# Sums over the feature blocks in RMS and layer norms: additions on GpSimd ahead of a single TensorE product

### What is the reference?

```python
def rms_norm(x, g):
    return x * rsqrt(mean(x * x, -1) + 1e-6) * g

def mixer_conv(h, conv_w, conv_b, ln_g, ln_b):
    z = h[..., :1024] * sigmoid(h[..., 1024:])
    z = depthwise_conv(z, conv_w, 31 taps) + conv_b
    return silu(layer_norm(z, ln_g, ln_b))      # mean and variance over 1024 features

for l in range(4):
    hn = rms_norm(x, pre_norm[l])
    h = hn @ w_in                               # mixer columns | memory queries | gates
    tok = mixer(h)
    mo = memory_attention(queries, rms_norm(mem, mem_norm[l]) @ w_mem_kv[l])
    br = concat(tok, mo) * silu(gate)
    x = x + rms_norm(br @ w_out, post_norm[l])
```

### What does the change do?

GpSimd adds the eight squared blocks (for the layer norm's mean the eight blocks of `z_out`) pairwise into a new buffer `total`, seven additions, and TensorE takes one product of `total` with ones. This holds for all RMS norms but the first two (the memory's and the one ahead of layer 0) and for both sums of the layer norm in layers 0 and 3. There is one `total`; the first addition of a norm waits until the product of the norm before has read it. A square now waits for the addition that has read its buffer. In the output projections all eight tiles run without products between them, and the one product comes behind the last.

```diff
+        total = sb("total", N, stack=region)
...
+        def added(k):
+            return max(k - 2, 1)
...
+            def sum_total(q, w):
+                pe.wait_ge(ms_taken, q)
+                pe.wait_ge(sq_added, 7 * (q - 1))
+                mm(ps[:, 6, 0:w], ones, total[:, 0:w], start=True, stop=True).then_inc(sums_done, 1)
...
-                    for k in range(KD):
-                        ins = mm(ps[:, 2, 0:w], ones, z_out[:, k, 0:w], start=k == 0, stop=k == KD - 1)
-                    ins.then_inc(mean_done, 1)
+                    pe.wait_ge(mean_added, 7 * (la + 1))
+                    mm(ps[:, 2, 0:w], ones, total[:, 0:w], start=True, stop=True).then_inc(mean_done, 1)
                     fill(GATES_WITHIN[l] * KD)
-                    for k in range(KD):
-                        pe.wait_ge(lsq_ready, 8 * la + k + 1)
-                        mm(ps[:, 4, 0:w], ones, sq[:, k % 2, 0:w], start=k == 0, stop=k == KD - 1).then_inc(lsq_used, 1)
+                    pe.wait_ge(lsq_added, 7 * (la + 1))
+                    mm(ps[:, 4, 0:w], ones, total[:, 0:w], start=True, stop=True).then_inc(lsq_used, 1)
...
-                sums = sum_steps(out_norm(l), w)
                 for i in range(8):
                     (rest_tile if l in PART_LAYERS else out_tile)(l, i)
-                    if i >= 2:
-                        next(sums)
-                for _ in sums:
-                    pass
+                sum_total(out_norm(l), w)
                 if l + 1 < LAYERS:
                     keys_values = filler(memory_steps(l + 2) if l < 2 else iter(()))
                     keys_values(3 * KD)
-                    sum_squares(in_norm(l + 1), WIDTH[l + 1] if l + 1 != 2 else N)
+                    sum_total(in_norm(l + 1), WIDTH[l + 1] if l + 1 != 2 else N)
                     keys_values(KD)
...
             def square(q, k, src, w):
-                if 8 * q + k >= 2:
-                    act.wait_ge(sq_used, 8 * q + k - 1)
+                if q < 2:
+                    if 8 * q + k >= 2:
+                        act.wait_ge(sq_used, 8 * q + k - 1)
+                elif k >= 2:
+                    act.wait_ge(sq_added, 7 * (q - 2) + added(k))
+                elif q == 2:
+                    act.wait_ge(sq_used, 16)
+                else:
+                    act.wait_ge(sq_added, 7 * (q - 2) - 1 + k)
                 a_.go(sq_ready, f(sq[:, k % 2, 0:w], src[:, k, 0:w], ACT.Square))
...
+            def add_square(q, k, w):
+                pool.wait_ge(sq_ready, 8 * q + k + 1)
+                if k == 1 and q > 2:
+                    pool.wait_ge(sums_done, q - 2)
+                old = sq[:, 0, 0:w] if k == 1 else total[:, 0:w]
+                g_.do(sq_added, nc.gpsimd.tensor_tensor(total[:, 0:w], old, sq[:, k % 2, 0:w], ALU.add))
...
                     for i in range(8):
...
+                        if i >= 3:
+                            add_mean(i - 2)
+                    add_mean(6)
+                    add_mean(7)
+                    for k in range(1, KD):
+                        pool.wait_ge(lsq_ready, 8 * la + k + 1)
...
+                        g_.do(lsq_added, nc.gpsimd.tensor_tensor(total[:, 0:w], old, sq[:, k % 2, 0:w], ALU.add))
...
+                        if i >= 4:
+                            add_square(out_norm(l), i - 3, w)
+                    for k in range(5, KD):
+                        add_square(out_norm(l), k, w)
+                else:
+                    add_squares(out_norm(l), w)
+                if l + 1 < LAYERS:
+                    add_squares(in_norm(l + 1), N if l + 1 == 2 else WIDTH[l + 1])
```

More of the change, by code:

```diff
@@ L327, in trunk_kernel @@
         hi_w, lo_w, hi_br, lo_br = (sem(n) for n in ("hi_w", "lo_w", "hi_br", "lo_br"))
+        sq_added, sums_done, mean_added, lsq_added = (sem(n) for n in ("sq_added", "sums_done", "mean_added", "lsq_added"))
         part_added, rest_done, logs = sem("part_added"), sem("rest_done"), sem("logs")
@@ L1221, in _ @@
                         if k >= 2:
-                            act.wait_ge(lsq_used, 8 * la + k - 1)
+                            act.wait_ge(lsq_added, 7 * la + added(k))
                         a_.do(lsq_ready, f(sq[:, k % 2, 0:w], z_out[:, k, 0:w], ACT.Square))
@@ L1425, in scale_memory, with add_squares @@
                     g_.go(mem_scaled, nc.gpsimd.tensor_scalar(memn[:, k, :], memr[:, k, :], gain[:, at:at + 1], None, ALU.mult))
+            def add_square(q, k, w):
[4 more added lines that the diff above has]
+                g_.do(sq_added, nc.gpsimd.tensor_tensor(total[:, 0:w], old, sq[:, k % 2, 0:w], ALU.add))
+            def add_squares(q, w):
+                for k in range(1, KD):
+                    add_square(q, k, w)
             scale_memory(0)
@@ L1434, in _, with add_mean @@
                     _, count, _ = CONV_TAPS[la]
+                    def add_mean(k):
+                        pool.wait_ge(conv_done, 8 * la + k + 1)
+                        if k == 1 and la:
+                            pool.wait_ge(sums_done, in_norm(l) - 1)
+                        old = z_out[:, 0, 0:w] if k == 1 else total[:, 0:w]
+                        g_.do(mean_added, nc.gpsimd.tensor_tensor(total[:, 0:w], old, z_out[:, k, 0:w], ALU.add))
                     for i in range(8):
@@ L1446, in _ @@
                             g_.do(tap_added, nc.gpsimd.tensor_tensor(to, old, new, ALU.add))
+                        if i >= 3:
+                            add_mean(i - 2)
+                    add_mean(6)
+                    add_mean(7)
+                    for k in range(1, KD):
+                        pool.wait_ge(lsq_ready, 8 * la + k + 1)
+                        if k == 1:
+                            pool.wait_ge(mean_done, la + 1)
+                        old = sq[:, 0, 0:w] if k == 1 else total[:, 0:w]
+                        g_.do(lsq_added, nc.gpsimd.tensor_tensor(total[:, 0:w], old, sq[:, k % 2, 0:w], ALU.add))
+                    pool.wait_ge(lsq_used, la + 1)
                     if l == 0:
@@ L1553, in norm @@
             def norm(q, w, k_op, kept=None):
-                dve.wait_ge(sq_used, 8 * q + 8)
+                if q < 2:
+                    dve.wait_ge(sq_used, 8 * q + 8)
+                else:
+                    dve.wait_ge(sums_done, q - 1)
                 v_.do(ms_taken, ve.tensor_scalar(rstd[:, 0:w], ps[:, 6, 0:w], 1.0 / D, RMS_EPS, ALU.mult, ALU.add))
@@ L1669, in _ @@
                         v_.do(centred, stt(v, ps[:, 2, 0:w], -1.0 / D, v, ALU.mult, ALU.add))
-                    dve.wait_ge(lsq_used, 8 * (la + 1))
+                    dve.wait_ge(lsq_used, la + 1)
                     v_.do(l_ms, ve.tensor_scalar(rstd[:, 0:w], ps[:, 4, 0:w], 1.0 / D, LN_EPS, ALU.mult, ALU.add))
```

### What does the profiler show before the change?

The page is one execution under the profiler, slowest core; times in us unless marked ns, Lnnn a source line. Parts: engine busy times, 40 slices in busy tenths (PEclk is TensorE's granted clock), DMA queues, the critical chain, the costliest instruction groups (busy, mean ns, idle before and its releaser), DMA issues.

```text
span 1668.3 us, 36359 instructions; the slowest of 8 cores (1650.9 to 1668.3 us)
## 1 busy us (share of the span) xinstructions
PE 1515.5 (91%) x13392; PEld 974.3 (58%) x13392; DVE 752.3 (45%) x1401; ACT 606.0 (36%) x1281; POOL 430.9 (26%) x700
## 2 busy tenths in 40 slices
PE   7999998799998899999999999999998879888966
PEld 4443343576443356666666667665467546677956
DVE  2099942503122554565556565432172334434822
ACT  3154426423252333434343354332124212224752
POOL 2167620340001353334443334320120111100200
PEclk9999887799999999999999998999999989898977
DMA  6222210221421212121112121111434412234432
GB/s 178 80 81 69 64 51 25 79 74 63 151 64 45 75 53 57 35 50 47 46 31 54 44 53 20 33 50 39 172 110 139 124 55 77 77 116 154 153 98 90
DMA packets 102627, 128.26 MB, mean 77 GB/s; under 512 B 73307, under 2 KB 77019, under 8 KB 101406
## 3 DMA queue, kind: packets, MB, share of 16 engines
q1 hardware_dynamic: 102454, 125.93, 25.3%
HBM read 116.31 MB, written 9.60 MB: 75 GB/s over the span
## 4 chain that ended last, share of the span: by engine, by line
PE 75%; issue 9%; DVE 8%; ACT 7%; DMA 1%; POOL 0%; DVEq 0%; ACTq 0%; SPq 0%; POOLq 0%
PE ps L547 30%; PE ps L870 14%; PE ps L622 4%; PE ps L606 3%; PE ps L650 3%; PE ps L571 3%; PE ps L892 3%; PE ps L712 2%; PE ps L668 2%; PE ps L746 1%; PE ps L701 1%; PE ps L594 1%; PE ps L849 1%; PE ps L639 1%; DVE ps L1657 1%
## 5 line engine op out<-in xcount | busy, mean ns | idle before, releaser
L547 PE MATMUL ps<-xn,ring 128*128 128x512 f32 x1168 | 567.8, 629 | 6.8 <-ACT z_in L1072 6.0
L547 PEld LDWEIGHTS ps<-xn,ring 128*128 128x128 f32 x1168 | 219.4, 198 | 256.6 <-issue 253.5
L1657 DVE SCALAR_TENSOR_TENSOR ps<-z_pad,apar,ps 128x512 f32<-128x512 f32 (+1 forms) x240 | 121.8, 594 | 0.2 <-issue 0.2
L547 PE MATMUL ps<-loc_n,ring 128*128 128x134 f32 x768 | 108.4, 299 | 3.1 <-DVE loc_n L1566 1.8
L547 PEld LDWEIGHTS ps<-loc_n,ring 128*128 128x128 f32 x768 | 101.4, 207 | 9.5 <-issue 8.9
L1446 POOL TENSOR_TENSOR z_pool<-z_pool,z_tap 128x512 f32<-128x512 f32 (+1 forms) x80 | 89.9, 1124 | 18.2 <-POOL z_pool L1446 14.8
L1456 POOL TENSOR_TENSOR na_bm<-na_bias,na_mask 67x2048 f32<-67x2048 f32 x8 | 37.1, 4633 | 214.6 <-DVE scores L1580 113.2
L1425 POOL TENSOR_SCALAR memn<-memr,gain 128x256 f32<-128x256 f32 x32 | 32.3, 1028 | 206.6 <-PE ps L668 109.3
L701 PE MATMUL ps<-square,exps 67*128 67x67 f32 (+1 forms) x224 | 28.2, 270 | 55.0 <-DVE exps L1595 27.7
L1183 ACT ACTIVATE z_tap<-z_pad,apar 128x512 f32<-128x512 f32 (+1 forms) x112 | 66.5, 628 | 31.4 <-POOL z_pool L1446 25.7
L622 PE MATMUL ps<-br,ring 128*128 128x512 f32 (+1 forms) x256 | 76.6, 444 | 0.0
(11 more groups left out here) (210 smaller groups left out, 2740.2 us busy)
## 6 DMA issues: line engine op xcount, KB each, us to landing
ring<-in_w_a SPq DMA_DIRECT2D x56, 512.0 KB, 3.9
ring<-in_w_b SPq DMA_DIRECT2D x37, 512.0 KB, 3.3
ring<-in_w_c SPq DMA_DIRECT2D x36, 512.0 KB, 3.6
ring<-in_w_out SPq DMA_DIRECT2D x16, 640.0 KB, 4.5
ring<-in_w_out SPq DMA_DIRECT2D x20, 512.0 KB, 3.6
ring<-in_w_mem SPq DMA_DIRECT2D x16, 512.0 KB, 3.8
spill_l<-ab SPq DMA_DIRECT2D x32, 128.0 KB, 2.5
inv_t<-spill_x SPq DMA_DIRECT2D x32, 128.0 KB, 2.9
```

What stands on the lines that cost most here:

```text
L547: ins = mm(ps[:, n % 2, 0:w], ring[:, n % RING, k * P:(k + 1) * P], src[:, k, 0:w], start=k == 0, stop=k == KD - 1)
L1657: v_.go(conv_taps[c % 2], stt(new, at(c), tap(c), old, ALU.mult, ALU.add))
```

### How long did it take before?

| | |
|---|---|
| runs before (us) | 1657.95, 1658.05, 1812.75; median 1658.05 |
| profiled execution, own time | 1669.83 us |
| profiled span, slowest core (all cores 1650.9 to 1668.3) | 1668.3 us |
| TensorE matmul / VectorE / ScalarE / GpSimd busy | 91% / 45% / 36% / 26% |
| mean granted TensorE clock, core 4 | 0.939 |
| chain that ended last | PE 75%, issue 9%, DVE 8%, ACT 7%, DMA 1%, POOL 0% |

### Faster or slower?

New time over old: 1.0113, so slower.

The kernel after is slower: the ratio of its times to those of the kernel before is 1.0113, 95% interval 1.0069 to 1.0158, which is 11 to 26 us (runs of 1673.46, 1677.31 and 1679.58 us against 1657.95 and 1658.05 us; the profiled execution is the one of 1679.58 us, span 1678.0 us, core 7). Some runs of either kernel have cores at a lower granted clock and are longer; the ratios leave them out, here 1690.22 and 1812.75 us of the kernel before and 1815.69 us of the kernel after. The forecast was 1652 us, a gain of 6 us.

What follows compares the result with a forecast made beforehand. TensorE sets the pace almost everywhere (91% busy), but at most norms the shorter chain decides. Terms -11 + 8.6 - 3.3 - 2 = -7.7 us, with 2 us given back for the clock, gave 1652 us, range 1642 to 1662.

Steps and rivals of the forecast that it cites:

- the forecast's largest cost: Wide norms ahead of layers 1 and 2: GpSimd's additions replace eight TensorE products, +4.3 us each, +8.6 us together.
- seven additions take 10.4 us, plus first square and last product, some 12 us: Wide norms ahead of layers 1 and 2: chain length on GpSimd, set against 7.86 us of eight products.
- The clock: TensorE idles some 12 us ahead of layers 1 and 2; for a lower clock there 2 us are given back.
- The layer norm of layer 0: Wide conv layer's layer norm: mean -7.5 us and variance -3.5 us, together -11 us.
- eight products of the mean less one: Layer 0's layer norm: mean's additions finish before TensorE arrives, one product remains, -7.5 us.
- The variance: Layer 0's layer norm: additions run beside the gate products and end some 3 us behind them, -3.5 us.
- The norms behind the output projections: Layer 0: five products less between tiles, two additions more at the end, -2.3 us; layer 1: -1 us.
- The narrow layers: Narrow layers give back about 2 us, nearly all in their layer norm.
- gains of 16 us: Forecast gains over the kernel: layer norm -11 us, norms behind output projections -3.3 us, narrow layers -2 us.
- losses of 11 us: Forecast losses ahead of layers 1 and 2: wide norms +8.6 us, and 2 us given back for the clock.

### Why was the prediction wrong?

**The main cause of the loss** is the forecast's largest cost, taken too small: in the two wide norms ahead of layers 1 and 2, seven dependent additions on GpSimd stand in the path of every engine in place of eight products on TensorE. Each norm grew by 6.8 and 7.1 us, and 1.1 and 1.4 us more went behind them, 16.3 us in all where 8.6 us and 2 us for the clock were forecast; the stages of the kernel together came to +13.3 us. With these two norms alone moved to GpSimd, each grew by 6.1 and 6.3 us in an otherwise unchanged kernel, and 0.8 and 1.5 us went behind them.

**The step that failed there** is "seven additions take 10.4 us, plus first square and last product, some 12 us". From the first square to the mean square the chain is 14.8 us. The additions do repeat every 1.47 us, as forecast, and all seven took 11.1 us: the third square has to wait until the first addition has read its buffer, so that GpSimd waits 0.86 us instead of 0.20 before the second addition, and the first additions take up to 1.71 us instead of 1.26 while VectorE is still scaling the blocks. The rest took 3.7 us instead of 1.6: the first addition needs two squares and starts 1.35 us behind the start of the first, and the product ran at half clock, 2.04 us instead of 0.98. The forecast also set its 12 us against the 7.86 us of the eight products alone, where the kernel before needed 8.74 us from the first square, so like for like it forecast 3.4 us and 6.0 us came. The rest of the growth came from the neighbours: the squares started 0.7 and 1.2 us later behind the mean square of the norm before (medians), and with only the norm behind layer 0's output projection moved to GpSimd, those of the next norm started 0.75 us later too.

**The clock** was forecast as 2 us in all. Filling the wait of the norm ahead of layer 1 with twelve products that nobody reads gave 2.0 us back (0.95 us up to the mean square, 1.06 us up to the next projection); ahead of layer 2 it gave 1.6 us. So the clock cost nearly twice the forecast, and still the smaller part: of the 7.8 us of the norm ahead of layer 1 and what follows it, 2.0 us are the clock in this wait, 0.75 us the neighbour and 5.1 us the chain itself.

**The layer norm of layer 0** was forecast at -11 us. The rows behind that step (8.57, 8.58 and 8.82 us) came from the slowest core, whose TensorE ran at 0.81 in that stage; on a core with full clock they are 7.03, 7.03 and 7.78 us. So eight products of the mean less one are worth 5.9 us there and not 7.5. The variance was the largest error of one stage, 4.5 us: it cost 1.0 us where 3.5 us were to be won. On the core of the rows centring to variance took 17.0 us, on the others 14.5 us, which is 2.5 us of the error. The other 2 us are the length of the chain, whose additions were to end some 3 us behind the gate products: they ended 6.4 us behind them on cores with full clock, and the whole stage takes 15.5 us on cores at full clock and at 0.81 alike. There too the product behind the wait took 2.04 us. Even on the core of the rows the gain would have been 1.5 us.

**The convolution** was not in the sum at all. VectorE sets its pace. In four blocks GpSimd's addition for the mean runs into VectorE's product of two SBUF tensors, which then takes 1.43 us instead of 0.69, so that the four blocks take 71.17 us instead of 68.22. With the addition held back until that product was done, they took 68.24 us again, and up to the centring 2.0 us came back on three of four cores with full clock, since the remaining time had been hidden behind TensorE's gates. The Trainium skill, "SBUF — State Buffer", section "Who interferes with whom", says that a VectorE instruction with two SBUF inputs contends with a GpSimd instruction that reads SBUF. The trace agrees: 0.74 us lost in each block, and none when the two are kept apart, while VectorE's next instruction, which reads one SBUF tensor, kept its 0.81 us beside the addition. Convolution and mean together gave -4.0 us.

**The norms behind the output projections** came out near the forecast: -1.4 us instead of -2.3 in layer 0, -1.0 us in one pair of traces and +1.6 us in another instead of -1 in layer 1. Layer 0's alone, moved to GpSimd in the kernel before, is a gain: ratio 0.9963, interval 0.9934 to 0.9992. There the tiles hide five of the seven additions. In the trace its own stages account for 1.5 us of that gain (-2.2 us up to the norm, +0.8 us behind it); another 2 us fell in layer 1, where nothing was changed.

**The narrow layers** were forecast at -2 us and gave nothing: the norms behind layer 2 and ahead of layer 3 cost 0.7 and 1.4 us, and layer 3 gave back 2.2 us, of which only 1.0 us in its layer norm.

Right was that 44 us less work on TensorE are worth almost nothing here, and that the chain that every engine waits for decides. The direction came out wrong because gains of 16 us were set against losses of 11 us, and the errors all lay on one side: 8 us in layer 0's convolution and layer norm, 6 us in the wide norms, 2 us in the narrow layers and 1 us behind layer 0.

Open: the two pairs of traces differ by -4.9 to +2.8 us in those parts of layers 1 and 2 where the change does nothing; the moments at which the clock falls differ there, but that they are the reason is not shown. With the two wide norms put back on TensorE the kernel took 1697 to 1703 us, and with them alone moved 1687 to 1709 us, on a chip where the kernel before has one comparable run, 1690 us: these times tell nothing apart, and what is said of the causes rests on the traces. On that chip, but not on another, kernels with the change's output projection had long stretches at a clock of 0.81 from the end of layer 0 on; whether the change makes them more frequent there is not shown.

### What carries over to other kernels?

Work taken from the busiest engine is worth what it is worth at the point where it stood: between tiles, which hide five of the seven additions, it gained; behind a point where all engines wait, only the length of the dependent chain counts, and a slower engine's seven steps lost to eight fast ones. Count that chain from its first input to its last output on both sides. Before pricing a stage, look at its granted clock on several cores: the page shows the slowest core, and a gain read from its rows may be smaller on the others. When GpSimd gets work beside a VectorE that sets the pace, look for VectorE instructions with two SBUF inputs that it will meet.

### What did the runs show of the hardware?

A GpSimd addition of 128x512 elements takes 1.26 us and the next dependent one starts 0.20 us later; at 128x134 it is 0.47 and 0.20 us. A VectorE product of two SBUF tensors that met one went from 0.69 to 1.43 us, and the additions that met VectorE's scaling took up to 1.71 us. A wait of 13.3 us brought TensorE's clock from 2.4 to 1.2 GHz, and what followed, 4.8 us of memory products instead of 3.7, had not left it at once. Shorter waits did so too: behind waits of 4.5 and 6.6 us the one product took 2.04 us instead of 1.10. Not expected was a third value, 0.81, in stretches of some 150 us that neighbouring cores begin together (cores 4 and 5 of the kernel before), in places that differ from chip to chip.
